# Layer 1 of a two-layer decoder: the pair's product of every third step made on GpSimd, as a product and two sums

### What does this kernel compute?

```python
def stick_breaking_attention(q, k, v):
    ...
    for i in range(nb):
        kend = (i + 1) * BLOCK
        z = jnp.einsum('bqhd,bkhd->bhqk', qp[:, i * BLOCK:kend], kp[:, :kend]).astype(jnp.float32) * scale
        qpos = i * BLOCK + jnp.arange(BLOCK)[:, None]
        kpos = jnp.arange(kend)[None, :]
        valid = (kpos >= META_PAD) & (kpos < qpos)
        log_beta = jax.nn.log_sigmoid(z)
        log_1m = jnp.where(valid, jax.nn.log_sigmoid(-z), 0.0)
        after = lax.cumsum(log_1m, axis=3, reverse=True) - log_1m
        a = jnp.where(valid, jnp.exp(log_beta + after), 0.0)
        outs.append(jnp.einsum('bhqk,bkhd->bqhd', a.astype(v.dtype), vp[:, :kend]))
    return jnp.concatenate(outs, axis=1)[:, META_PAD:]


def stick_breaking_mixer(h, w_in, w_out):
    ...
    o = stick_breaking_attention(q.reshape(shp), k.reshape(shp), v.reshape(shp))
    return (o.reshape(b, l, SB_WIDTH) * jax.nn.silu(g)) @ w_out
```

### Which lines change?

In the steps with g % 3 == 1, corner steps excepted (96 of 296), VectorE leaves its product out. GpSimd makes it instead: it multiplies e0 by e1 into the buffer of the pair's sum, adds that to e1 in place, and then adds e0 as before. `weights` waits for the new sum of GpSimd in those steps, and the counts of VectorE's products are adapted.

```diff
+def pool_product(g):
+
+    return g % 3 == 1 and g % NS > 0
+
+
+def pool_products(g):
+
+    return sum(pool_product(k) for k in range(g + 1))
...
             def pair_sum(g):
 
                 p, w = (8, 128) if g % NS == 0 else (128, 256)
-                po.wait_ge(s_t, g + 1)
                 po.wait_ge(s_sp, g - 1)
+                if pool_product(g):
+                    po.wait_ge(s_e, g + 1)
+                    n = pool_products(g)
+                    e.tensor_tensor(out=sx[g % 2], in0=e_sb[g % 4][:, :, 0, :], in1=e_sb[g % 4][:, :, 1, :], op=ALU.mult).then_inc(s_tm, 1)
+                    po.wait_ge(s_tm, n)
+                    e.tensor_tensor(out=e_sb[g % 4][:, :, 1, :], in0=sx[g % 2], in1=e_sb[g % 4][:, :, 1, :], op=ALU.add).then_inc(s_tp, 1)
+                    po.wait_ge(s_tp, n)
+                else:
+                    po.wait_ge(s_t, g + 1 - pool_products(g))
                 e.tensor_tensor(out=sx[g % 2][0:p, :, 0:w], in0=e_sb[g % 4][0:p, :, 0, 0:w], in1=e_sb[g % 4][0:p, :, 1, 0:w],
                                 op=ALU.add).then_inc(s_s, 1)
...
             def product(g):
 
                 p, w = (8, 128) if g % NS == 0 else (128, 256)
+                if pool_product(g):
+                    return
                 dv.wait_ge(s_e, g + 1)
...
             def weights(g):
                 p, w = (8, 128) if g % NS == 0 else (128, 256)
-                dv.wait_ge(s_t, g + 1)
+                dv.wait_ge(s_t, g + 1 - pool_products(g))
+                dv.wait_ge(s_tp, pool_products(g))
                 dv.wait_ge(s_X, g + 1)
```

More of the change, by code:

```diff
@@ L413, in build @@
         s_sig, s_gate = sem('s_sig'), sem('s_gate')
+        s_tm, s_tp = sem('s_tm'), sem('s_tp')
         s_z1, s_e, s_t, s_s, s_sp, s_P, s_cy, s_X, s_a, s_o, s_mix = (
```

### Where does the old version spend its time?

How to read it: one execution, slowest core, us unless ns; L and a number is a source line. 1 busy time by engine, 2 the same in 40 slices (tenths; PEclk the granted TensorE clock), 3 DMA queues, 4 the chain that set the end, 5 groups by cost and what they waited for, 6 DMA issues and landing times.

```text
span 1389.5 us, 27228 instructions; the slowest of 8 cores (1378.1 to 1389.5 us)
## 1 busy us (share of the span) xinstructions
PE 1122.5 (81%) x8496; PEld 503.8 (36%) x8496; DVE 941.6 (68%) x1242; ACT 896.7 (65%) x1447; POOL 604.8 (44%) x604
## 2 busy tenths in 40 slices
PE   2676878887887766889988998899889998887875
PEld 1322333333444334334344343343433433422222
DVE  3781364445455235489999998999989989888422
ACT  2343355445454332598898988988889889899422
POOL 2000062043151322365565555655655555555476
PEclk9998999999999988799999999999999999988899
DMA  9932350161150661520020100200202000000056
GB/s 206 187 62 51 79 170 17 47 188 39 39 162 9 176 124 46 122 32 1 2 32 2 27 7 1 32 2 1 32 1 32 2 1 1 2 1 2 30 197 196
DMA packets 58234, 82.02 MB, mean 59 GB/s; under 512 B 15568, under 2 KB 44496, under 8 KB 58096
## 3 DMA queue, kind: packets, MB, share of 16 engines
q1 hardware_dynamic: 40640, 61.06, 15.0%
q0 software_dynamic: 17456, 19.24, 9.6%
HBM read 70.04 MB, written 20.45 MB: 65 GB/s over the span
## 4 chain that ended last, share of the span: by engine, by line
PE 35%; DVE 18%; ACT 16%; issue 15%; POOL 7%; SPq 4%; DMA 3%; ACTq 1%; DVEq 1%; POOLq 0%
PE ps L667 7%; DVE arena L1382 6%; PE ps L836 5%; PE ps L829 5%; ACT ps L1152 4%; SPq L462 4%; ACT arena L1137 3%; DVE arena L1238 3%; ACT arena L1146 3%; PE ps L923 3%; PE ps L935 2%; PE ps L912 2%; POOL arena L642 2%; PE ps L889 2%; PE ps L786 2%
## 5 line engine op out<-in xcount | busy, mean ns | idle before, releaser
L621 POOL TENSOR_TENSOR arena<-arena 128x512 f32<-128x512 f32 (+1 forms) x296 | 373.2, 1261 | 320.9 <-DVE arena L1372 244.3
L1382 DVE TENSOR_TENSOR arena<-arena,ps 128x1024 bf16<-128x1024 f32 (+1 forms) x296 | 355.6, 1201 | 15.7 <-ACT ps L1152 13.8
L1137 ACT ACTIVATE arena<-ps 128x1024 f32<-128x1024 f32 x288 | 292.4, 1015 | 0.9 <-PE ps L895 0.9
L1372 DVE SCALAR_TENSOR_TENSOR arena<-arena 128x512 f32<-128x512 f32 (+1 forms) x296 | 229.6, 776 | 43.1 <-ACT arena L1137 38.1
L1152 ACT ACTIVATE ps<-ps 128x512 f32<-128x512 f32 (+1 forms) x296 | 170.8, 577 | 81.0 <-PE ps L912 43.8
L836 PE MATMUL ps<-arena 128*128 128x512 bf16 (+1 forms) x832 | 203.3, 371 | 10.3 <-DMA arena<-w 8.5
L667 PE MATMUL ps<-arena 128*128 128x512 bf16 (+3 forms) x840 | 179.1, 364 | 34.2 <-ACT arena L1059 16.6
L1146 ACT ACTIVATE arena<-arena 128x512 bf16<-128x512 f32 x288 | 178.9, 621 | 0.2
L935 PE MATMUL ps<-arena 128*64 128x256 bf16 x1152 | 132.8, 291 | 27.0 <-DVE arena L1382 18.7
L912 PE MATMUL ps<-arena 128*128 128x512 bf16 x288 | 112.5, 391 | 22.8 <-ACT arena L1146 22.4
L1184 DVE SCALAR_TENSOR_TENSOR arena<-ps,arena 128x512 f32<-128x512 f32 x66 | 46.5, 747 | 121.8 <-POOL arena L549 121.8
(11 more groups left out here) (125 smaller groups left out, 1395.4 us busy)
## 6 DMA issues: line engine op xcount, KB each, us to landing
arena<-x SPq DMA_DIRECT2D x32, 512.0 KB, 6.2
arena<-w POOLq DMA_DIRECT2D x13, 1024.0 KB, 14.3
hd<-arena SPq DMA_DIRECT2D x17, 512.0 KB, 3.0
arena<-hd SPq DMA_DIRECT2D x16, 512.0 KB, 4.3
out<-arena SPq DMA_DIRECT2D x16, 512.0 KB, 4.4
arena<-arena SPq DMA_DIRECT2D x32, 135.0 KB, 3.1
arena<-wout POOLq DMA_DIRECT2D x2, 2048.0 KB, 26.6
x1d<-arena SPq DMA_DIRECT2D x12, 256.0 KB, 2.9
```

The source lines that it names most:

```text
L621: e.tensor_tensor(out=sx[g % 2][0:p, :, 0:w], in0=e_sb[g % 4][0:p, :, 0, 0:w], in1=e_sb[g % 4][0:p, :, 1, 0:w], op=ALU.add).then_inc(s_s, 1)
L1137: e.activation(out=e_sb[g % 4], in_=zs.rearrange('p (s r q) -> p s r q', s=2, r=2), func=AF.Exp).then_inc(s_e, 1)
L1372: e.scalar_tensor_tensor(out=eb[0:p, :, 1, 0:w], in0=eb[0:p, :, 0, 0:w], scalar=1.0, in1=eb[0:p, :, 1, 0:w], op0=ALU.add, op1=ALU.mult).th ...
L1382: e.tensor_tensor(out=out, in0=e_sb[g % 4][0:p, :, :, 0:w], in1=X.unsqueeze(2).to_broadcast([p, 2, 2, w]), op=ALU.mult).then_inc(s_a, 1)
```

### What were the times without the change?

| | |
|---|---|
| time, median of 3 runs | 1390.09 us (1388.83 to 1391.13) |
| the profiled execution | 1391.11 us, span 1389.5 us on the slowest core |
| spans of the 8 cores | 1378.1 to 1389.5 us |
| busy in the span | PE 81%, DVE 68%, ACT 65%, POOL 44% |
| busy from 900 to 1040 us (inside layer 1) | PE 125.2, DVE 128.7, ACT 122.3, POOL 79.8 of 140 us |
| granted TensorE clock in that stretch | 1.00 |

### What was predicted before the run?

No engine alone was taken as the limit; the time between ScalarE's exponentials and logarithm of a step mattered. 96 x (1.6 - 0.8) = 77 us turned 1390 into 1467; predicted 1465 us, 8 times in 10 between 1425 and 1505.

### Did it help?

Change in run time: +8.7%.

The changed kernel takes 1509.79 us (median of 4 runs, 1509.41 to 1511.75) against 1389.46 us before: a ratio of 1.0867, 95% interval 1.0848 to 1.0886, slower by 120 us. The profiled execution has a span of 1507.9 us on its slowest core. The groups of the whole page answer to the earlier trace rows; columns are line, engine, operation, form, count, then busy us, mean ns, and the idle time in front with what ended most of it.

The account below looks back on a forecast made before the run.

Parts of the forecast that it names:

- the direction: Whole kernel: slower with chance 0.93, within 0.2% 0.03, faster 0.04.
- the place: Between ScalarE's exponentials and logarithm of the same step: three GpSimd instructions would stand there in 96 steps, 3.82 us.
- the delay: ScalarE's logarithm in 96 steps would start at about 915.1 instead of 913.46, 1.6 us late, once in three steps.
- what is given back: ScalarE's waits before the exponentials of the sums, 0.27 us a step, can go: 0.8 us in three steps.
- VectorE's relief: VectorE's product, 0.79 us, leaves 96 steps; claimed to help only the vanishing of ScalarE's waits.
- The prediction's way to a faster kernel: VectorE is the true limit, buffers hide GpSimd's longer path, a fifth of 76 us shows: 1375 us; faster 0.04.

Follow-up runs that it names:

- e0: Not a run: a data operand, e_sb[g % 4][:, :, 0, :] in the code, which GpSimd multiplies by e1 and later adds.
- e1: Not a run: a data operand, e_sb[g % 4][:, :, 1, :] in the code, multiplied by e0 and added to that product.

### Why was the prediction wrong in size?

**The main cause.** The change makes the kernel 120 us slower because GpSimd's product and two sums stand one behind the other between ScalarE's exponentials of a step and its logarithm of that step, and ScalarE, which works in program order, waits for the last of them: its idle time before the logarithms went from 0.2 to 134.5 us, 132.4 of it for GpSimd. Averaged over the trace (the first three steps of each chunk left out), 3.46 us lay between the two before; the chain of three needs 4.88 us. With VectorE's 96 products left out and only GpSimd's old sum in that place the kernel took 1376.36 us, with two GpSimd instructions there 1399.27, with three 1509.79, with four 1644.23. So the second cost 23 us, the third 110 and the fourth 134, which is 1.40 us a time, about its own duration (1.27) and its hand-over (about 0.15).

**Right: the direction, the place and, partly by luck, the delay.** The prediction priced the delay at 1.6 us in each of 96 steps, 154 us in all, from one step of the timeline, where the logarithm came 2.89 us after the exponentials and the new chain would take about 4.5 us. Measured were 134.5 / 96 = 1.40 us. Both terms were too short, and the errors partly cancel. The stretch was 3.46 us on average and not 2.89. The chain was 4.88 us on average and not 4.5, as GpSimd started 0.37 us behind the exponentials instead of 0.2 and the third instruction took 1.49 us instead of 1.27.

**Wrong: what is given back, the step that failed.** In each step ScalarE also takes the exponential of the sums that TensorE makes from the logarithms, and waits for them. The prediction let these waits, 0.27 us a step and 0.8 us in three, vanish behind the late logarithm, and so took 77 us off the 154. They fell by 18.9 us only, 0.20 us in three steps. Of the three waits, two lie between the exponentials of such a step and its logarithm, in the very stretch that GpSimd's chain spans. There ScalarE waits for TensorE while GpSimd works on; without that wait it would only wait longer for GpSimd. Only the third wait, right behind the late logarithm, is saved: it went from 0.26 to 0.04 us a time, 25.3 to 4.9 us in all, while the two others together went from 55.7 to 57.2 us. A fourth GpSimd instruction in the same place shows it a second time: with the third wait used up, 134 of the 136 us of extra GpSimd time (96 x 1.42) came through, although ScalarE had 62.1 us of these waits left; they even grew, to 112.6 us.

With the two measured terms the sum is 96 x (1.40 - 0.20) = 115 us, so 1505 us; the predicted 1465 us rest on a gift of 0.8 us in three steps.

**Right: VectorE's relief pays for little.** The prediction gave it no term of its own. With the same 96 products left out and put nowhere, the kernel took 1376.36 us against 1391.04 us, 15 us less, where a kernel limited by VectorE would have gained 76. In the change the freed time turns into waiting: VectorE's idle time before its products grew from 43.1 to 137.0 us. The prediction's way to a faster kernel was that a fifth of these 76 us shows, because buffers hide GpSimd's longer path. The fifth is about what the relief alone gave; it is the hiding that failed, as 87 of the 96 logarithms waited for GpSimd by more than 0.1 us.

**Not in the sum: the collision with VectorE.** In the affected steps the third GpSimd instruction took 1.49 us on average and not 1.27, as VectorE makes the next step's product meanwhile. With that product left out, it took 1.27 us and the kernel 1484.22 us: the collision is worth at most 26 of the 120 us. It belongs to the delay of 1.40 us, so it doesn't come on top.

**What stays open.** As many extra GpSimd instructions placed outside the chain still cost 54 us (1444.89 us against 1391.04). The load of GpSimd matters too, for the most part through the same wait of ScalarE (0.2 to 51.6 us). How the 54 us divide between a GpSimd that is occupied when its next sum is due and VectorE's stretched products stays open, and how much of the change's 120 us would remain if its instructions had the room of a whole further step wasn't tried.

### What carries over to other kernels?

Before moving work to an engine with idle time, take the stretch between the instruction that feeds it and the one that waits for it on an engine that works in order, and compare its length with the whole chain that will stand there; GpSimd's idle share of 56% said nothing about it here. Idle time of the waiting engine was a reserve here only outside that stretch (25.3 us fell to 4.9); inside it the waits ran side by side with the new chain and gave nothing back (55.7 and 57.2 us). Below the point where the chain fills the stretch an instruction was cheap but not free (23 us for 96 of them); past it, each further one cost its full duration and hand-over (134 us).

### What did the runs show of the hardware?

VectorE's product, which reads both inputs from SBUF, doesn't run beside a GpSimd tensor instruction. A product that takes 0.68 us alone (as at 910.76 us in the kernel before) took 1.50 us from 912.42 us on in the changed one; GpSimd's sum had begun at 912.11 and ended at 913.38, and the product ended 0.54 us after it. The whole trace of the kernel before says the same: the 162 products with no GpSimd instruction beside them take 0.68 us on average, the 125 that begin while one is under way 0.92 us, and these end 0.57 us behind it. It holds the other way round: in the changed kernel the 77 GpSimd instructions that begin during a product take 1.55 us on average, the others 1.27. VectorE's weights, with one input in PSUM, aren't stretched: in the kernel before 286 of the 288 large ones had a GpSimd instruction beside them and took 1.22 us, as did the two without. Over the whole kernel the mean of the products went from 776 to 913 ns with the change, and to 1054 ns with 192 extra GpSimd sums outside the chain. The Trainium skill, "SBUF — State Buffer", section "Who interferes with whom", says that a VectorE instruction with two SBUF inputs contends with a GpSimd instruction that reads SBUF, and calls the pair of ports that the two share an exclusive lock. The trace agrees with the 1.50 and the 1.55 us.

GpSimd's product and its first sum of 128x512 f32 take about the same time, 1272 and 1286 ns, where VectorE makes 1 + e0 times e1 in one instruction of 0.68 us. The Trainium skill, "GPSIMD Engine Reference", section "8. Key points", puts VectorE at about twice GpSimd's speed for elementwise work. The trace agrees for one instruction, 1.27 / 0.68 = 1.9; for this product, which needs two on GpSimd with a hand-over between them, it is 2.7 / 0.68 = 4.

In the last chunk, which has no projections of a next one, TensorE's granted clock fell further with the change. The stretches of the two kernels that hold that chunk (us, busy us of PE, PEld, DVE, ACT, POOL with counts, granted clock, DMA), before and then after:

```profile
1222.00:1298.00 76.00, 59.40 (x391) 18.98 (x391) 67.44 (x79) 70.75 (x105) 44.53 (x35) 0.86 0.01 1
```

```profile
1320.00:1420.00 100.00, 69.61 (x393) 20.06 (x399) 63.70 (x67) 71.08 (x105) 76.46 (x59) 0.67 0.00 1
```

TensorE waited more for ScalarE there, 23.2 instead of 8.6 us before its matmuls of the sums, and its mean clock is 0.67 instead of 0.86, a larger part of the time at the lower of its two levels (1.2 and 2.4 GHz). With the change it cost nothing that can be seen: ScalarE's idle time before the exponentials of the sums is 4.5 us in that chunk after and 4.6 us before, while its wait for GpSimd there is 16.9 us. The eight cores show it too. Their granted clock in that chunk (from the third step's exponentials to the last logarithm) lay between 0.63 and 0.69, and all took 98.0 to 98.2 us. In the kernel before, without the wait for GpSimd, the core at 0.80 took 78.2 us and those at 0.87 took 77.2 or 77.3 us.
